# A decoder layer on one core: a place of its own for the first root, key products a head later, values between single slabs, the fourth up slab ahead of conditioning, the last up tiles as full slabs

### What does this kernel compute?

```python
mod = dot(silu(c), w_ada) + b_ada                       # 2048 x 12288, conditioning
shift1, scale1, gate1, shift2, scale2, gate2 = split(mod, 6)
h = x * (1 + scale1) + shift1
q, k, v, u_a, v_a = split(dot(h, w_in), ...)            # 2048 x 5120
attn = moba_attention(q, k_all, v_all, pos0, rel_bias)  # samples: 256 cached keys and values each
u_a = gelu(u_a); v_a = layer_norm(gelu(v_a))            # v_a of the samples is an output too
gm = chunk_spatial_gate(u_a, v_a, w_s, b_s)
mixed = concatenate([rms_norm(gm), rms_norm(attn)])
x = layer_norm(ALPHA * x + gate1 * dot(mixed, w_out))   # 2048 x 2048
h = x * (1 + scale2) + shift2
up = dot(h, w_up)                                       # 2048 x 11008
a, b = split(causal_conv3(up) + b_conv)
y = layer_norm(ALPHA * x + gate2 * dot(silu(a) * b, w_down))   # 5504 x 2048
```

### What was edited?

The first root (of the sum over the gated half) gets memory apart from the tile `VAs`, so ScalarE waits for the store of `va` only ahead of the second root. The products of sequence h with its cached keys stand ahead of the output slab of the head after. The value products of the samples stand with one output slab between two of them up to the sixth, and the slabs with them; the conditioning burst of slab 15 follows the sum for the samples. The fourth up slab is loaded in the main list and no longer behind the last conditioning slabs. The last two column tiles of the up projection come as four slabs of four row tiles and two column tiles, where they came as eight half slabs. The host packs that weight to match.

```diff
@@ -79,12 +79,12 @@
 S_IN = 0
 S_OUT = S_IN + IN_N
 S_UP = [S_OUT + 32, S_OUT + 128, S_OUT + 224]
-S_DN = [S_UP[0] + 64, S_UP[1] + 64, S_UP[2] + 48]
+S_DN = [S_UP[0] + 64, S_UP[1] + 64, S_UP[2] + 44]
 
 
 def slab_columns(s):
 
-    tail = S_UP[2] + 40 <= s < S_DN[2] or (s >= S_DN[2] and (s - S_DN[2]) % 6 == 5)
+    tail = s >= S_DN[2] and (s - S_DN[2]) % 6 == 5
     return SLAB // 2 if tail else SLAB
 
 
...
@@ -254,7 +254,8 @@
         hot, _ = place("hot", [BUCKETS + 1, REL_N], over=o_vn)
         rbias, _ = place("rbias", [BUCKETS + 1, HEADS], over=o_vn + 1568)
         bvec, _ = place("bvec", [HEADS, 2 * REL_N], over=o_vn + 1632)
-        RR, _ = place("RR", [P, 2 * ROWS], over=o_vas)
+        RRb, _ = place("RRb", [P, ROWS], over=o_vas)
+        RRa, _ = place("RRa", [P, ROWS], over=o_va + 6144 + 1536)
         VA0, _ = place("VA0", [P, 1024], over=o_h)
         VA1, _ = place("VA1", [P, 1024], over=o_hl)
         Lp, _ = place("Lp", [P, 2 * 384], over=o_va)
...
@@ -674,18 +674,21 @@
             take(pe, "S past 1", 7)
             past_scores(0)
             new_scores()
-            for h in range(1, HEADS + 1):
-                if h < HEADS:
-                    scores(h)
+            for h in range(1, HEADS):
+                scores(h)
                 if h >= 2:
                     attend(h - 2)
-                if h < HEADS:
+                    past_scores(h - 1)
+                out_slab(h - 1)
+                if h == HEADS - 1:
                     past_scores(h)
-                out_slab(h - 1)
                 turn_probabilities(h - 1)
+            out_slab(7)
+            turn_probabilities(HEADS - 1)
+            attend(HEADS - 2)
 
             pe.wait_ge(s_prob, 1)
-            b = take(pe, "s PT", 4)
+            b = take(pe, "s PT", 7)
             for hh in range(2):
                 for kt in range(2):
                     mm = nc.tensor.transpose(b[:, (2 * hh + kt) * P:(2 * hh + kt + 1) * P], Ls[:, hh * ROWS + kt * P:hh * ROWS + (kt + 1) * P], ident)
...
@@ -694,21 +697,22 @@
             for hh in range(2):
                 mm = nc.tensor.transpose(b[0:SAMP, hh * P:(hh + 1) * P], Ls[:, hh * ROWS + PAST:(hh + 1) * ROWS], ident)
             fill(mm, "s PN")
+            out_slab(8)
             attend(HEADS - 1)
-            out_slab(8)
             take(pe, "O 0", 0)
             take(pe, "O 1", 1)
             past_values(0)
-            sum_squares("sum b", 7, 2, 8, 0, SEQ)
             past_values(1)
+            sum_squares("sum b", 4, 2, 8, 0, SEQ)
             out_slab(9)
             past_values(2)
             out_slab(10)
             past_values(3)
             out_slab(11)
             past_values(4)
+            out_slab(12)
             past_values(5)
-            out_slab(12)
+            out_slab(13)
             past_values(6)
             past_values(7)
             released(pe, "s PN")
...
@@ -719,15 +723,15 @@
                 if h == 3:
                     fill(mm, "O 0")
             fill(mm, "O 1")
-            out_slab(13)
+            out_slab(14)
             released(pe, "O 0")
             released(pe, "O 1")
             b = take(pe, "OT", 5)
             nc.tensor.transpose(b[:, 0:P], OS[:, 0:P], ident)
             fill(nc.tensor.transpose(b[:, P:2 * P], OS[:, P:2 * P], ident), "OT")
-            out_slab(14)
+            out_slab(15)
             sum_squares("sum s", 4, 3, 8, SEQ, ROWS)
-            out_slab(15)
+            bursts_after(S_OUT + 15)
 
             def turn_rows(g, ln):
 
...
@@ -773,11 +777,12 @@
 
 
             def up_group(s, i0, job, it, per, halves=2, units=None):
-                banks = [0, 1, 2, 3] if halves == 2 else [0, 2]
-                for j in range(8):
-                    pe.wait_ge(h2_ready, j // 2 + 1)
-                    products(s + j, i0 + j, lambda kk: tile(hH, 2 * j + kk), lambda kk: tile(hL, 2 * j + kk),
-                             banks, j == 0, j == 7, taking=lambda t: take(pe, (job, banks[t]), banks[t], it, per))
+                banks, deep = ([0, 1, 2, 3], 2) if halves == 2 else ([0, 2], 4)
+                n = KT // deep
+                for j in range(n):
+                    pe.wait_ge(h2_ready, (j * deep + deep - 1) // 4 + 1)
+                    products(s + j, i0 + j, lambda kk: tile(hH, deep * j + kk), lambda kk: tile(hL, deep * j + kk),
+                             banks, j == 0, j == n - 1, ktiles=deep, taking=lambda t: take(pe, (job, banks[t]), banks[t], it, per))
                     if units is not None and j % BURST == BURST - 1:
                         for k in range(i0 + j - BURST + 1, i0 + j + 1):
                             ada_slab(k % RING, units * 4 + ada_turn_of(A_UP + k), k, units + Q_UP)
...
@@ -849,7 +854,7 @@
             issued = HALF
             for i in range(-1, S_UP[0]):
                 limit = ada_through(i - 2) + (BURST if i < 2 else ADA_RING)
-                if i < S_OUT + 15:
+                if i < S_OUT + 17:
                     limit = min(limit, A_LATE)
                 if issued <= A_LATE < limit:
                     sp.wait_ge(kv_used, 2 * NSEQ)
...
@@ -861,13 +866,13 @@
                     load(s, io["w_in"], s, s % RING)
                 elif s < S_UP[0]:
                     load(s, io["w_out"], s - S_OUT, s % RING)
-                elif s < S_UP[0] + AHEAD:
+                elif s < S_UP[0] + RING:
                     load(s, io["w_up"], s - S_UP[0], s % RING)
             for a in range(issued, A_UP):
                 load_ada(a, a % ADA_RING)
             with sp.Fori(0, 2) as u:
                 for i in range(16):
-                    load(u * 16 + (S_UP[0] + i + AHEAD), io["w_up"], u * 16 + (i + AHEAD), (i + AHEAD) % RING)
+                    load(u * 16 + (S_UP[0] + i + RING), io["w_up"], u * 16 + (i + RING), i % RING)
                     load_ada(u * 16 + (A_UP + i), i % RING)
 
             def stream(s0, source, index0, n):
...
@@ -878,13 +883,13 @@
                 for j in range(n // 4 * 4, n):
                     load(s0 + j, source, index0 + j, (s0 + j) % RING)
 
-            stream(S_UP[0] + 35, io["w_up"], 35, 29)
+            stream(S_UP[0] + 36, io["w_up"], 36, 28)
             stream(S_DN[0], io["w_down"], 0, 32)
             stream(S_UP[1], io["w_up"], 64, 64)
             stream(S_DN[1], io["w_down"], 32, 32)
             stream(S_UP[2], io["w_up"], 128, 40)
-            for j in range(8):
-                load(S_UP[2] + 40 + j, io["w_up_tail"], j, j % RING, SLAB // 2)
+            for j in range(4):
+                load(S_UP[2] + 40 + j, io["w_up_tail"], j, j)
             for g in range(4):
                 for j in range(6):
                     s = S_DN[2] + 6 * g + j
...
@@ -1006,7 +1011,7 @@
             def root(a, job, lo=0, hi_col=ROWS):
 
                 b = filled(act, job)
-                release(nc.scalar.activation(RR[:, a * ROWS + lo:a * ROWS + hi_col], b[:, lo:hi_col], ACT.Sqrt, scale=1.0 / 1024, bias=eps_col(0)), job)
+                release(nc.scalar.activation((RRa, RRb)[a][:, lo:hi_col], b[:, lo:hi_col], ACT.Sqrt, scale=1.0 / 1024, bias=eps_col(0)), job)
 
             def mix_hi_at(k):
 
...
@@ -1038,22 +1043,22 @@
                 release(nc.scalar.activation(tile(proj, g, 0, SEQ), b[:, 0:SEQ], ACT.Copy), ("PV", g))
 
             def attention():
-                act.wait_ge(va_stored, 16)
+                root(0, "sum a")
                 act.wait_ge(v_stored, 16)
-                root(0, "sum a")
                 for k in range(4):
                     mix_hi_at(k)
                 exponentials(0)
                 for k in range(4, 8):
                     mix_hi_at(k)
                 act.wait_ge(k_stored, 16)
-                for h in range(1, HEADS + 1):
+                for h in range(1, HEADS):
                     if h >= 2:
                         copy_turned(h - 2)
                         out_step(h - 1)
                         attended(h - 2)
-                    if h < HEADS:
-                        exponentials(h)
+                    exponentials(h)
+                copy_turned(HEADS - 2)
+                out_step(7)
 
 
                 act.wait_ge(s_logit, 1)
...
@@ -1062,11 +1067,13 @@
                                              bias=small[:, 58 + hh:59 + hh], accum_out=small[:, 60 + hh:61 + hh])
                 e.then_inc(s_exp, 1)
                 copy_turned(HEADS - 1)
-                out_step(8)
+                attended(HEADS - 2)
                 b = filled(act, "s PT")
                 release(nc.scalar.activation(PTs[:, :], b, ACT.Copy), "s PT")
+                out_step(8)
                 attended(HEADS - 1)
                 out_step(9)
+                act.wait_ge(va_stored, 16)
                 root(1, "sum b", 0, SEQ)
                 out_step(10)
                 for k in range(8, 12):
...
@@ -1218,12 +1225,12 @@
                         if i == 8:
                             up_silu(g + G1st, g + (G1st - G0))
                 if ph == 2:
```

(32 more changed lines are left out.)

### Where does the old version spend its time?

The page is one execution under the profiler, slowest core; times in us unless marked ns, Lnnn a source line. Parts: engine busy times, 40 slices in busy tenths (PEclk is TensorE's granted clock), DMA queues, the critical chain, the costliest instruction groups (busy, mean ns, idle before and its releaser), DMA issues.

```text
span 1486.6 us, 29173 instructions
## 1 busy us (share of the span) xinstructions
PE 1389.8 (93%) x11350; PEld 1314.0 (88%) x11350; DVE 847.9 (57%) x1379; ACT 572.9 (39%) x832; POOL 111.1 (7%) x252
## 2 busy tenths in 40 slices
PE   6999999997997994999999999999999999999992
PEld 5998898896886883889999999999999999998992
DVE  2476556576664445554665545566665445665555
ACT  3533222353541224643444333444443333444333
POOL 1000000032110000000110000010110000011001
PEclk9999999998998996999999999999999999999996
DMA  9999998875565985568545544445445444543521
GB/s 381 361 333 381 340 352 301 329 247 208 189 225 202 353 308 204 211 256 298 193 157 170 168 160 165 162 149 174 165 153 173 165 160 151 174 155 120 190 95 64
DMA packets 89758, 324.86 MB, mean 219 GB/s; under 512 B 10637, under 2 KB 10637, under 8 KB 89296
## 3 DMA queue, kind: packets, MB, share of 16 engines
q1 hardware_dynamic: 81792, 294.69, 55.7%
q0 software_dynamic: 6880, 24.10, 4.6%
q10 hardware_dynamic: 1008, 4.98, 0.9%
HBM read 318.05 MB, written 5.67 MB: 218 GB/s over the span
## 4 chain that ended last, share of the span: by engine, by line
PE 89%; DVE 4%; DMA 3%; ACT 2%; issue 1%; SPq 0%; POOL 0%; POOLq 0%; ACTq 0%; DVEq 0%
PE ps L437 27%; PE ps L438 26%; PE ps L439 26%; PE ps L453 5%; ACT xT L1150 1%; DMA adaY<-w_ada 1%; DMA KV<-values 1%; PE ps L739 1%; DVE wL L1260 1%; DMA raw<-w_up 1%; DVE xT L1675 1%; DVE xT L1674 1%; DMA raw<-w_down 1%; ACT H L1164 1%; PE ps L749 0%
## 5 line engine op out<-in xcount | busy, mean ns | idle before, releaser
L1260 DVE TENSOR_TENSOR wL<-raw,wH 128x1024 fp32r<-128x1024 f32 (+1 forms) x376 | 451.4, 1211 | 405.6 <-ACT wH L908 403.5
L908 ACT ACTIVATE wH<-raw 128x1024 fp32r<-128x1024 f32 (+1 forms) x376 | 391.8, 1049 | 649.7 <-PE ps L439 567.4
L437 PE MATMUL ps<-hL,wH 128*128 128x288 f32 x2016 | 604.0, 300 | 9.3 <-DVE wL L1260 4.8
L438 PE MATMUL ps<-hH,wL 128*128 128x288 f32 x2016 | 602.1, 299 | 0.0
L439 PE MATMUL ps<-hH,wH 128*128 128x288 f32 x2016 | 601.0, 298 | 0.0
L437 PEld LDWEIGHTS ps<-hL,wH 128*128 128x128 f32 x2016 | 382.2, 190 | 23.1 <-issue 11.2
L438 PEld LDWEIGHTS ps<-hH,wL 128*128 128x128 f32 x2016 | 381.3, 189 | 0.5 <-issue 0.5
L439 PEld LDWEIGHTS ps<-hH,wH 128*128 128x128 f32 x2016 | 380.6, 189 | 0.0
L437 PE MATMUL ps<-ffL,wH 128*128 128x288 f32 x688 | 205.8, 299 | 3.6 <-ACT U L1185 3.6
L438 PE MATMUL ps<-ffH,wL 128*128 128x288 f32 x688 | 204.1, 297 | 0.0
L439 PE MATMUL ps<-ffH,wH 128*128 128x288 f32 x688 | 203.5, 296 | 0.0
(11 more groups left out here) (224 smaller groups left out, 984.0 us busy)
## 6 DMA issues: line engine op xcount, KB each, us to landing
raw<-w_up SPq DMA_DIRECT2D x168, 512.0 KB, 3.5
ada<-w_ada SPq DMA_DIRECT2D x112, 512.0 KB, 6.5
raw<-w_down SPq DMA_DIRECT2D x84, 512.0 KB, 3.5
raw<-w_in SPq DMA_DIRECT2D x80, 512.0 KB, 7.9
adaX<-w_ada SPq DMA_DIRECT2D x40, 512.0 KB, 5.4
adaY<-w_ada SPq DMA_DIRECT2D x40, 512.0 KB, 7.4
raw<-w_out SPq DMA_DIRECT2D x32, 512.0 KB, 4.9
KV<-keys POOLq DMA_DIRECT2D x16, 512.0 KB, 5.6
```

Source lines behind the costliest of these rows:

```text
L437: nc.tensor.matmul(out, wH[:, w:w + P], rhs_lo(kk), start=start, stop=False)
L438: nc.tensor.matmul(out, wL[:, w:w + P], rhs_hi(kk), start=False, stop=False)
L908: nc.scalar.activation(wH[:, o:o + cols], raw[:, o:o + cols], ACT.Copy).then_inc(hi_done, 1)
L1260: vec_tt(wL[:, o:o + cols], raw[:, o:o + cols], wH[:, o:o + cols].bitcast(F32), ALU.subtract).then_inc(split_done, 1)
```

### How fast was the old version?

| | |
|---|---|
| median of 3 runs | 1485.65 us (1481.79 to 1486.28) |
| profiled execution | 1488.32 us, span 1486.6 us |
| PE busy | 1389.8 us (93%) |
| DVE busy | 847.9 us (57%) |
| ACT busy | 572.9 us (39%) |
| POOL busy | 111.1 us (7%) |
| DMA | 324.86 MB, mean 219 GB/s |

### What was expected?

The prediction took TensorE to bound the kernel nearly everywhere, with gains where it starves. Its terms, 6.6 + 13.5 + 6 + 1.5 + 1.5 - 2.5 = 26.6 us saved, gave about 1459 us, range 1450 to 1469.

### What happened to the run time?

Faster: a run takes 2.2% less time than it did.

The changed kernel takes 1451.18 us in the median (1447.23 to 1452.09, 4 runs), the kernel before 1485.23 us (1481.79 to 1486.28, 4 runs) on the same chip: 34.05 us less, a ratio of 0.9778 with a 95% interval of 0.9761 to 0.9796. The profiled executions have spans of 1445.6 and 1486.6 us. That pair lies 41 us apart, as one came from the fast end of its kernel and the other from the slow end; so sizes are taken from medians, and the traces show where the time went.

What follows compares the result with a forecast made beforehand.

Steps and rivals of the forecast that it cites:

- its sign: Whole kernel: faster with chance 0.95, within 0.3% with 0.03, slower with 0.02.
- The term for it: Fourth up slab ahead of the row statistics: loaded earlier, they start near 556.5 us, 14 us sooner; 13.5 taken.
- 1.5 for the clock: Whole kernel: a gain of 1.5 us in the sum, which the prediction's wording leaves unnamed.
- The first root: First norm: with its own place, the reciprocal starts at about 360 us; with the key products' move, 6.6 us saved.
- the key products move behind the first output slab: Before the first output slab: products waiting for the second key buffer no longer precede it; counted within the 6.6 us.
- The tail of the up projection: End of the up projection: full slabs in place of half slabs save 1.5 us.
- The values between single slabs: Values stretch: one slab between value products covers part of TensorE's 6.0 and 4.8 us waits; 6 us saved.
- the samples' sum: Decode root's chain, after the last attention slab and partly behind one conditioning burst: 1 us lost.
- the decode softmax: Decode softmax: one slab less of cover, 1.5 us lost.

### Why was the prediction right in its sign and range, and which of its terms were wrong?

The forecast was 1459 us, 26.6 us less than before, with a range of 1450 to 1469. The changed kernel took 1451.18, 34.05 us less: inside the range, near its fast edge. The main mechanism was right. That the sum came near is in part luck, as one term was too large and two were too small.

**The main cause is the place of one load in the queue.** The fourth weight slab of the up projection stood behind the last conditioning slabs, whose loads wait for TensorE to free their slots. VectorE's list has the split of that slab ahead of the layer norm's row statistics, so the norm stood behind a load that it doesn't use: TensorE was done with the conditioning slab that held the queue at 557.95 us, the up slab was issued at 559.20 and landed at 568.47, and VectorE was idle for 15.51 us. With that load alone put back into the changed kernel it took 1468.2 us, 17.0 more; with that load alone moved in the kernel before it took 1464.3 against 1481.66, 17.4 less. Half of the whole result is this one.

**The term for it was too small, 13.5 us against 15.3 to 15.5 of waiting.** The forecast had the row statistics start near 556.5 us, once the rows were transposed (the transposes ended at 556.04; the 557.95 that it names is the end of the conditioning products), which made 14 us, and struck off half a us for the conditioning slabs. In the changed kernel the statistics start 1.1 us after the last residual, while the last rows are still being transposed; in the kernel before that would be near 555.2, an estimate from the two traces. The conditioning slabs cost nothing on the chain. With the load put back, the remaining 1.5 us are the clock: the twelve products that spread the norm's rows took 3.51 us there at a granted clock of 0.50, and 2.03 at 1.00 in the changed kernel. The forecast had 1.5 for the clock as a term for the whole kernel, so 15.0 stand against 17.0. The 1.5 us don't belong to the long wait alone: of six traces in which these products waited only 1.9 us, four have them at 2.02 us and two at 3.35 and 3.36.

The Trainium skill, "TensorE: Matmul & The Clock Gate", section "HAM oscillation — how this bites in real kernels", describes a wait on DMA that leaves the next work at the lower rate. The two traces with a wait of over 17 us agree with it, at 3.51 us for the products behind it; the two slow cases behind 1.9 us show that here a long wait was not the only way to it. The Trainium skill, "DMA: Bandwidth & Descriptors", section "Queues, rings and completion order", says that each DMA engine takes descriptors in ring order. The trace fits that: the slab, issued last behind eight conditioning loads within 6 us, took 9.16 to 9.27 us to land, where the median for such slabs is 3.5. How much of this is the order and how much the shared bandwidth, no run separates.

**The first root was right.** The forecast said that ScalarE waits for the store of `va` only because the root's memory overlies the stored tile, and took 6.6 us. With the root back over that tile the kernel took 1457.51 us, 6.3 more, and the first output slab started at 371.91 instead of 365.33. The forecast also had the key products move behind the first output slab. With them back a head earlier the kernel took 1452.22, 1.0 more, which the times can't tell from none; the slab then started 1.2 us later, but the value products behind it 0.9 us earlier, so no gain of this step is shown.

**The tail of the up projection was mis-sized most, 1.5 against 5.7.** The forecast gave the full slabs 1.5 us without a working. It is a case of what one ring slot is worth in time: with half slabs a slot holds half the work of TensorE, and VectorE's convolution and gating of the group before, with one split between them, take about 9 us. With the eight half slabs put back the kernel took 1456.88 us, 5.7 more, and TensorE waited 1.11, 1.25 and 2.37 us; the last of these was ScalarE standing for late down slabs ahead of the copy that frees a bank.

**The values between single slabs gave nothing that can be seen, where the forecast had 6 us.** It read 10.8 us of waits for values and for banks and took 6 of them for time to be won. With the later value products back in their old order the kernel took 1449.88 us, 1.3 less than the changed one; by what each gained on the kernel before in its own round it is 2.3 more. The two can't be told apart. The waits did become shorter by some 2 us net of the new one, and TensorE was busy 2.1 us longer for the same products, at a mean granted clock of 0.93 against 0.96; that the order caused this is not shown. Of the two losses that the forecast set against it, the samples' sum showed a new wait of 0.8 us against 1 us, and the decode softmax no wait at all against 1.5 us. So a net of 3.5 us was forecast for this stretch, and none is shown for its order.

**The sum.** The parts put back one at a time give 17.0 + 6.3 + 5.7 + 1.0 - 1.3 = 28.7 us of the 34.05, when each time is taken against the changed kernel's 1451.18. But that was timed in another round, and the kernel before moved from 1485.23 to 1483.41 and 1481.66 between the rounds. Taken by what each run still gained on the kernel before in its own round, the same parts come to 18.8 + 8.2 + 7.5 + 2.9 + 2.3 = 39.7. The whole lies between the two sums, so the size of a part is good to about 2 to 4 us, and whether anything is left over is open. What no run put back could hold some of it: the second root's steps behind the fifth accumulation, the sum over the attention behind the second value product, the last head's order, and the late conditioning loads, which the changed kernel holds back for two slabs longer. The forecast came out near the result in part because its misses cancel: about 2 us too little for the fourth slab and 4.2 for the tail, against 3.5 too much for the values. The 1.5 us for the clock were not isolated by any run.

### What carries over to other kernels?

Look at what stands ahead of a chain in each engine's own list, not only at what the chain needs: a layer norm stood 15 us behind a weight load that it never reads, because one split stood ahead of it and the load sat in a queue behind loads that wait for slots. A prefetch ring should be counted in microseconds of work, not in slots: four full slabs at the tail were 12.8 us of products and four half slabs are 6.4, while the preparing engine had a block of about 9 us of other work. Waits of 2 to 4 us that a trace shows one by one are not money in hand: here 2 us less of them bought nothing that could be seen. Price them by undoing the order and timing it.

### What did the runs show of the hardware that was not expected?

The groups of eight up slabs in the second and third phase take 25.60 us in some traces and 25.81 in others, for the same work, with the granted clock at 1.00 in both and no wait that the profile names. The kernel before has 25.81 in both phases, the changed kernel 25.60 in both, the one with the tail put back 25.81 in the second and 25.60 in the third. With 13 such groups that is 2.7 us of the 41 between the two profiled spans. It doesn't follow the edits: of the four kernels with one earlier part put back and the changed kernel's lists in these phases, two (the root, the key products) show 25.81 in both phases and two (the fourth slab, the values) 25.60. Each kernel was traced once, and the cause was not found.

The granted clock also differs ahead of any edit: up to the first turned rows the kernel with only the fourth slab moved runs the same lists as the kernel before, and reached them at 505.26 us, the other at 508.02. From the first value products on, the granted clock was 0.96 in the one and 0.92 in the other. A stage's gain read from one pair of traces was therefore good to about 3 us here.

The twelve products that spread the norm's rows, behind the same wait of 1.9 us and with TensorE at 1.00 before it, took 2.02 us in four traces and 3.35 or 3.36 in two.
